# Query weights behind the output weights in the load queue, and one w_ada sum moved into the first heads

### Which function is being tuned?

```python
mod_lat = jax.nn.silu(c) @ w_ada[layer] + b_ada[layer]
sh1, sc1, gt1, sh2, sc2, gt2 = jnp.split(mod_lat[:, None, :], N_MOD, axis=-1)
h_lat = rms_norm(x_lat, g_pre_mix[layer]) * (1.0 + sc1) + sh1
y_lat = concat([conformer_conv(...), neighbourhood_attention(...)]) @ w_out[layer]
x_lat = x_lat + gt1 * rms_norm(y_lat, g_post_mix[layer])
h_lat = rms_norm(x_lat, g_pre_ffn[layer]) * (1.0 + sc2) + sh2
# peer_ffn, for each of 8 heads:
qh = (hc @ w_q).reshape(n, PEER_HEADS, 2, PEER_DK // 2)
s = jnp.einsum("nhpd,hpkd->nhpk", qh, sub_keys)     # scores of 2 x 128 keys, then the 16 best pairs
act = jax.nn.gelu(jnp.einsum("nd,nhkd->nhk", hc, u_emb[idx]))
f_lat = jnp.einsum("nhk,nhkd->nd", g * act, v_emb[idx])
x_lat = x_lat + gt2 * rms_norm(f_lat, g_post_ffn[layer])
```

### Which lines change?

The loads of `w_ada` tiles 0 to 3 stand about one pair of `w_in` tiles earlier in the queue. `wq[0]` to `wq[2]` are loaded right behind `w_out`, ahead of tiles 13 and 14; tile 15 stands behind the keys; `wq[3]` and `wq[4]` come next, and `wq[5]` to `wq[7]` wait for all heads. On VectorE sum 9 moves to the first round of heads, and each later one of the rounds by one, so that two sums instead of three stand behind the gate rows.

```diff
--- before.py
+++ after.py
@@ -494,10 +494,15 @@
                 load_tile(i)
             sp.wait_ge(ones_set, 1)
             sp.dma_start(macc[0:1].rearrange("p a n -> p (a n)"), io["b_rows"]).then_inc(brow_in, 16)
-            for m in range(ADAS):
-                for i in range(6 + 2 * m, 8 + 2 * m):
+            for m in range(2):
+                load_mod(m)
+                load_tile(6 + m)
+            for m in range(2, ADAS):
+                for i in range(4 + 2 * m, 6 + 2 * m):
                     load_tile(i)
                 load_mod(m)
+            for i in range(12, 14):
+                load_tile(i)
 
             for i in range(14, 18):
                 load_tile(i)
@@ -517,16 +522,24 @@
             for k in range(0, KD, 2):
                 sp.dma_start(w_out[:, k:k + 2], io["w_out"][k * P:(k + 2) * P, :].rearrange("(k p) n -> p k n", p=P))\
                   .then_inc(wout_in[k // 2], 16)
-            for m in range(EARLY + ADAS, NADA):
+
+            def load_wq(h):
+                sp.dma_start(wq[h], io["wq_t"][h]).then_inc(wq_in[h], 16)
+
+            for h in range(3):
+                load_wq(h)
+            for m in range(EARLY + ADAS, NADA - 1):
                 load_mod(m)
-            sp.dma_start(wq[0], io["wq_t"][0]).then_inc(wq_in[0], 16)
 
             sp.wait_ge(biased, HEADS)
             sp.dma_start(keys_sb, io["keys_t"]).then_inc(keys_in, 16)
-            for h in range(1, PH):
-                if h == 4:
-                    sp.wait_ge(out_mm, HEADS)
-                sp.dma_start(wq[h], io["wq_t"][h]).then_inc(wq_in[h], 16)
+            load_mod(NADA - 1)
+            load_wq(3)
+            load_wq(4)
+
+            sp.wait_ge(out_mm, HEADS)
+            for h in range(5, PH):
+                load_wq(h)
             for half in range(NH):
                 sp.wait_ge(out_done, half + 1)
                 cols = slice(half * HALF, (half + 1) * HALF)
@@ -1211,6 +1224,8 @@
             for g in range(1, PAIRS + 1):
                 if g < PAIRS:
                     biased_scores(2 * g)
+                if g == 1:
+                    add_mod(EARLY)
                 copy_probs(2 * g - 2)
                 if g < PAIRS:
                     biased_scores(2 * g + 1)
@@ -1219,11 +1234,11 @@
                 if g < PAIRS:
                     normalise(2 * g + 1)
                 if g >= 2:
-                    add_mod(EARLY + g - 2)
-            add_mod(EARLY + PAIRS - 1)
+                    add_mod(EARLY + g - 1)
+            add_mod(EARLY + PAIRS)
             for m in range(2):
                 gate_row(m)
-            for m in range(EARLY + PAIRS, NADA):
+            for m in range(EARLY + PAIRS + 1, NADA):
                 add_mod(m)
 
 
```

### What did one profiled run look like?

One profiled execution on the slowest core, in us unless ns is written; L12 is line 12 of the kernel. 1 busy time (PEld: TensorE's weight loads), 2 busy tenths in 40 slices (PEclk: granted clock), 3 DMA queues, 4 the chain that ended last, 5 costly groups with the idle time before them and its releaser, 6 DMA issues.

```text
span 633.7 us, 5895 instructions; the slowest of 8 cores (628.2 to 633.7 us)
## 1 busy us (share of the span) xinstructions
PE 466.1 (74%) x1838; PEld 231.1 (36%) x1844; DVE 371.8 (59%) x989; ACT 169.5 (27%) x399; POOL 124.9 (20%) x139
## 2 busy tenths in 40 slices
PE   2468899998998656686767778768767667676774
PEld 0027655553554632242333334324322222222221
DVE  0059899986887865655545655555555554343443
ACT  1168542234524211311311311221131131111112
POOL 2000000000000332223322322233232323233200
PEclk9997999999999879898999988789888898889788
DMA  8993988496969899999999999999999999999991
GB/s 234 341 312 103 311 287 231 158 293 235 337 221 315 319 302 337 345 338 337 328 336 344 339 342 340 322 344 335 342 337 343 335 341 338 330 344 336 340 337 39
DMA packets 30433, 192.46 MB, mean 304 GB/s; under 512 B 3329, under 2 KB 3585, under 8 KB 9793
## 3 DMA queue, kind: packets, MB, share of 16 engines
q0 software_dynamic: 18432, 134.23, 62.5%
q1 hardware_dynamic: 11970, 57.86, 27.8%
HBM read 191.55 MB, written 0.52 MB: 303 GB/s over the span
## 4 chain that ended last, share of the span: by engine, by line
DMA 58%; DVE 17%; PE 13%; issue 6%; ACT 2%; SPq 2%; POOL 1%; DVEq 0%
DMA wide_reg<-in_peer_uv,idx 23%; DMA ada_reg<-in_peer_uv,idx 19%; DMA macc<-in_peer_uv,idx 9%; PE ps L786 8%; DMA wide_reg<-in_w_in_t 5%; DVE conv_reg L1138 5%; DVE macc L1124 4%; PE ps L577 2%; DMA ada_reg<-in_w_ada 2%; DVE wide_reg L1065 2%; DVE wide_reg L1087 1%; PE ps L673 1%; ACT conv_reg L986 1%; SPq L469 1%; SPq L477 1%
## 5 line engine op out<-in xcount | busy, mean ns | idle before, releaser
L1435 DVE CUSTOM_DVE_ANT_0 wide_reg<-wide_reg,ps 128x1024 f32<-128x1024 f32 x63 | 76.9, 1221 | 94.9 <-DMA wide_reg<-in_peer_uv,idx 94.9
L1041 POOL DMA_INDIRECT ada_reg<-in_peer_uv,idx x52 | 48.9, 941 | 320.7 <-DVE idx L1375 210.8
L1435 DVE CUSTOM_DVE_ANT_0 wide_reg<-ada_reg,ps 128x1024 f32<-128x1024 f32 x52 | 63.5, 1221 | 76.8 <-DMA ada_reg<-in_peer_uv,idx 76.8
L786 PE MATMUL ps<-wide_reg 128*128 128x512 f32 x132 | 67.2, 653 | 19.0 <-ACT wide_reg L986 19.0
L786 PE MATMUL ps<-ada_reg,conv_reg 128*128 128x512 f32 x112 | 58.7, 673 | 29.8 <-ACT conv_reg L986 29.8
L1041 POOL DMA_INDIRECT wide_reg<-in_peer_uv,idx x63 | 59.4, 944 | 104.8 <-PE ps L786 103.3
L786 PE MATMUL ps<-wide_reg,conv_reg 128*128 128x512 f32 x120 | 60.7, 649 | 18.7 <-ACT conv_reg L986 18.7
L786 PE MATMUL ps<-ada_reg,wide_reg 128*128 128x512 f32 x96 | 50.9, 678 | 21.4 <-ACT wide_reg L986 21.4
L577 PE MATMUL ps<-wide_reg 128*128 128x158 bf16 (+2 forms) x480 | 57.1, 282 | 6.1 <-DVE wide_reg L1087 4.2
L992 ACT ACTIVATE conv_reg<-conv_reg 128x2 f32<-128x2 f32 x64 | 13.0, 203 | 144.4 <-DVE conv_reg L1435 144.4
L786 PEld LDWEIGHTS ps<-wide_reg 128*128 128x128 f32 x132 | 27.0, 211 | 60.1 <-issue 31.2
(11 more groups left out here) (186 smaller groups left out, 547.5 us busy)
## 6 DMA issues: line engine op xcount, KB each, us to landing
ada_reg<-in_w_ada SPq DMA_DIRECT2D x20, 1024.0 KB, 8.8
wide_reg<-in_w_in_t SPq DMA_DIRECT2D x20, 512.0 KB, 6.7
wide_reg<-in_w_out SPq DMA_DIRECT2D x4, 1024.0 KB, 13.6
qkv_reg<-in_wq_t SPq DMA_DIRECT2D x4, 1024.0 KB, 25.4
slab_reg<-in_xs SPq DMA_DIRECT2D x6, 512.0 KB, 22.6
qkv_reg<-in_w_ada SPq DMA_DIRECT2D x3, 1024.0 KB, 21.9
slab_reg<-in_wq_t SPq DMA_DIRECT2D x3, 1024.0 KB, 17.1
slab_reg<-in_bias SPq DMA_DIRECT2D x5, 288.0 KB, 7.4
```

What stands on the lines that cost most here:

```text
L786: last = nc.tensor.matmul(bank(F_BANKS + h), diag[n % DIAGS], uv_buf[n % PAIR_BUFS][:, D + h * HALF:D + (h + 1) * HALF], start=(n == 0), s ...
L1041: pool.indirect_dma_start(uv_buf[n % PAIR_BUFS], None, io["peer_uv"], bass.IndirectOffsetOnAxis(ap=idx[:, n:n + 1], axis=0)).then_inc(uv_i ...
L1435: nc.vector.tensor_tensor_reduce(prod, uv_buf[n % PAIR_BUFS][:, 0:D], banks(Y_BANKS), 1.0, 0.0, ALU.mult, ALU.add, dots[:, n:n + 1]).then_ ...
```

### What were the times without the change?

| | |
|---|---|
| median of 3 runs | 636.41 us (636.33 to 638.86) |
| profiled execution | 635.52 us, span of its slowest core (core 2) 633.7 us |
| spans of the cores | 628.2 to 633.7 us, granted clock 0.925 to 0.938 |
| busy, share of the span | TensorE 74%, VectorE 59%, ScalarE 27%, GpSimd 20% |
| gathers (software queue) | 134.23 MB, 62.5% of 16 DMA engines' span |
| all other loads (hardware queue) | 57.86 MB, 27.8% |
| last product of the output projection done, ScalarE starts on y | 192.50 us |
| index list of the first head written | 215.28 us |
| load of `w_ada` tiles 13 to 15 issued | from 170.03 us on, over 13.38 us |
| `wq[0]` issued; keys; `wq[1]` to `wq[7]` | 183.45; 185.45; 185.93 to 190.1 us |

### What was expected?

The prediction took the gathers, waiting for the first index list, to set the end. To 636.4 us it added 2.5 us for the late last w_ada tile, early gain included, shaded by 1 us: 637.8 us, range 634.0 to 641.0.

### Did it help?

Run time went up by 0.84%.

| | before | after |
|---|---|---|
| median | 636.68 us (4 runs, 636.33 to 638.86) | 641.87 us (4 runs, 641.45 to 642.92) |
| ratio | | 1.0084, 95% interval 1.0067 to 1.0101: 5.2 us slower |
| span of the slowest core in the profiled execution | 633.7 us (core 2) | 640.2 us (core 7) |
| from the issue of the `g_rows` loads to the gating of y, mean of 8 cores | 37.97 us | 43.79 us |
| first index list written, mean of 8 cores | 213.62 us | 219.20 us |

The issue of the `g_rows` loads marks the end of the input projection (SyncE waits for its last piece), and the gating of y is VectorE's first work after the last `w_ada` sum. Counting from that issue takes out how early or late a core reaches its heads, which differs by up to 4 us between the cores of one run. The distance grew by 5.8 us, the index list came 5.6 us later, and the time grew by 5.2 us.

What follows compares the result with a forecast made beforehand.

Steps and rivals of the forecast that it cites:

- The end moves with the first index list: At the final gathers: they fill the last 420 us and start when the first index list is ready, about 215.5 us.
- Loading wq sooner frees nothing by itself: In the load queue before the gathers: the last wq loads end at about 216 us, so loading them sooner gains nothing.
- The early part gives 1 us: In the early loads: one 1 MB w_ada tile no longer queues ahead of the tile the chain awaits, gaining 1 us.
- One sum fewer behind the gate rows is worth 1.1 us at most, and is lost here: On VectorE behind the gate rows: one sum fewer gives at most 1.1 us, only if the last w_ada tile is there.
- The last tile lands at 194 to 196 us, a microsecond less with the early gain, and its sum ends at about 196, 2.5 us late: In the load queue: 12.6 million bytes through the last w_ada tile make its sum end at about 196 instead of 193.6.
- I shade by 1 us, as the queue may run faster once it is never empty: On the summed time: 1 us taken off because the load queue may run faster once it is never empty.

### Why it came out slower, and why by more than forecast

The main cause of the 5.2 us (636.68 to 641.87 us, ratio 1.0084) is the place of the last `w_ada` tile in the load queue. Three `wq` loads and the keys, 4.2 million bytes that nobody needed before 200 us, had been put ahead of it. VectorE works in order, and its sum stands ahead of the gating of y, h2, the search and the first index list. With the old order of these loads alone put back, and everything else left as changed, the kernel took 633.7 us, against 635.5 us of the kernel before on the same chip (ratio 0.9974), and none of the last three sums waited for a load on any core.

**"The end moves with the first index list."** Right. The list came 5.6 us later on the mean of the cores, the time grew by 5.2 us. In the six other kernels that were run the list's shift and the time's shift agree to about 1 us: -1.4 and -1.7 us with the old order, +2.8 and +2.7 with tile 15 ahead of the keys, +0.6 and +0.4 with one `wq` ahead.

**"Loading wq sooner frees nothing by itself."** Right. The queue was filled (327 GB/s from 175 to 185 us instead of 164) and ran dry at 210 us; the DMA engines then moved next to nothing until the gathers began at 221 us.

**"The early part gives 1 us."** Wrong. It gave nothing: with the early order undone the ratio was 1.0072 instead of 1.0084, and from the gains of the first norm to the first convolution tap the cores took 33.68 us before and 33.62 us after. The forecast read a gain out of one row, the 5.94 us wait for a `w_in` tile, and guessed that the tile ahead of it was to blame; after the change the same wait was 5.84 us. Core 2 reached the end of its input projection 1.65 us sooner, but on the mean of the cores there was no shift (153.51 and 153.58 us).

**"One sum fewer behind the gate rows is worth 1.1 us at most, and is lost here."** Right. Alone on the kernel before, it shortened the way to the gating by 1.0 us on the mean of the cores (37.97 to 36.96 us); the time was 633.9 against 635.1 us, ratio 0.9988 with an interval from 0.9970 to 1.0006. In the change the wait for tile 15 swallowed it.

**"The last tile lands at 194 to 196 us, a microsecond less with the early gain, and its sum ends at about 196, 2.5 us late."** This is the term that was mis-sized. On core 2 the tile landed at 196.7 us and its sum ended at 199.1. Counted from the end of the input projection, so without the early microsecond, the forecast had the sums end 3.5 us later; on the mean of the cores it was 5.8. Most of these 2.3 us lie in the bytes: the forecast stopped the count at the tile's own last byte, 12.6 million. When the tile had landed, 13.2 million had moved on core 2: 9 us at 283 GB/s, 10 at 337, 10 at 327 and 11.7 at 343; on the eight cores it was 13.15 to 13.42 million. The 0.6 million on top take 1.8 us at 340 GB/s. Where they belong was not settled. The Trainium skill (DMA: Bandwidth & Descriptors, Queues, rings and completion order) says that one load is split over up to 16 engines, each of which takes the work of its own ring in order, and that loads of one issuing engine need not complete in the order of issue. By that a load could still wait for its slowest engine while the others are already at what stands behind; the surplus of 0.6 million bytes would fit, but no run shows the engines singly. Keeping `wq[3]` and `wq[4]` out of the queue until 11 us before the landing changed nothing (the way to the gating was 43.9 us, as in the change), so the moment of their issue is not the source.

The speed in the forecast was 330 to 361 GB/s; from 165 us on the full queue ran at 327 to 343. The 361 GB/s came from one stretch of ten microseconds before the change, and none of these stretches of the changed kernel reached it. On core 2 the sum of the tile began 42.8 us after the end of the input projection where the forecast had 39.4, the middle of its landing times; the surplus bytes are about half of that difference, and the lower speed is the rest. The Trainium skill (HBM Reference, Specifications) gives about 358 GB/s as a core's share when both cores of a pair stream; the full queue of the changed kernel, with all eight cores loading, ran below that, while the one stretch before lay just above it.

**"I shade by 1 us, as the queue may run faster once it is never empty."** Wrong, and it had no row behind it. The full queue did not run faster, and the shading took another microsecond off a sum that was already too small. The forecast was 637.8 us, 1.4 us above the time before, where 5.2 us were measured: of the 3.8 us between them 1 us is the early gain that was not there, 1 us this shading, and nearly 2 us the late landing. The direction was right, and the measured time lies just above the stated range of 634 to 641 us.

The count of bytes ahead of the tile is what explains the cost. With the tile moved ahead of the keys, 1.05 million bytes less, the ratio fell from 1.0084 to 1.0043. With one `wq` ahead instead of three and the keys still ahead it was 1.0007, and with neither 0.9974. The forecast counted for the last tile alone. The three `wq` also made tile 13 late, by 3.0 to 7.0 us, and once the last tile stood ahead of the keys it was that tile which set the end on four of the eight cores.

### What carries over to other kernels?

A load queue served in order is a schedule: before moving a load forward, list what stands behind it, add the bytes up to and including the load whose consumer is on the chain, and divide by the rate that the trace shows for a full queue; here 0.6 to 0.8 million bytes more, about 2 us, had moved by the time that the load was there. Do the same for each earlier load that the same engine waits for. A hole in the queue is worth filling only if the stage that starts after it waits for the data; here that stage waited for an index list, and the queue simply stood still later. Take times from one core with care: measure from a common event on the same core, and over all cores, before booking a microsecond as gain.

### What did the runs show of the hardware?

TensorE came back slow from its wait. In the kernel after, core 2, it sat idle 6.62 us before the last gate rows, and in the stretch from 195 to 205 us its mean granted clock was 0.66, between the two levels of 1.2 GHz and 2.4 GHz, where before it was 1.00. The timeline of TensorE after, and the same line before:

```profile
199.15 5.88 PE L658 MATMUL ps<-macc,ones 128*128 128x512 f32 x8 [6.62 <-DVE macc L1137]
```

```profile
192.30 5.31 PE L645 MATMUL ps<-macc,ones 128*128 128x512 f32 x12
```

Eight products took 5.88 us, 0.74 us each, against 0.44 us each before. It cost little: from the gating to the index list core 2 took 21.9 us instead of 21.7. Apart from that, cores of one execution differ in how late the queue serves them: from the `g_rows` issue to the gating it was 42.1 us on core 1 and 45.4 us on core 7 in the changed kernel, while before all cores agreed within 0.02 us, since there VectorE, not the queue, set the distance. In the changed kernel it goes by neighbours (cores 0 and 1, 2 and 3, 4 and 5, 6 and 7): the core whose `g_rows` issue came earlier, each counted from its own start, took 42.1 to 43.2 us and the other 44.4 to 45.4. The early one moved 121 to 152 GB/s in the first 2 us and 330 to 379 in the next 9, the late one nothing and then 276 to 298. The same order holds in all twelve such pairs of the three other kernels with three `wq` ahead. What makes it so was not tried.
